# Attention probabilities scaled by the reciprocal of their sum before they are turned

### Which function is being tuned?

```python
def masked_softmax(scores, mask):
    s = jnp.where(mask, scores, -jnp.inf)
    lse = jax.nn.logsumexp(s, axis=-1, keepdims=True)
    return jnp.exp(s - lse), lse[..., 0]

# neighbourhood attention; the dilated one has the same form per branch
scores = einsum('bhrcqe,bhrcke->bhrcqk', qg, kg) * (hd ** -0.5) + bias
p, _ = masked_softmax(scores, col_ok)
out = einsum('bhrcqk,bhrcke->bhrcqe', p, vg)
```

### What does the change do?

ScalarE gets a second pass over the probabilities of each unit, a copy scaled by the reciprocal of the sum, after VectorE has taken that reciprocal, now one unit at a time; TensorE turns a unit after this pass. The spreading copy on GpSimd and the turning of reciprocals on TensorE are gone. On VectorE the second addition and the multiplication become one addition per head into YB, which moves ahead of the next unit's low parts, and the reciprocal of unit u+1 stands after the mask of unit u+2. On ScalarE the order is exponential of u+1, other work of unit u, scaling pass of u+1.

```diff
--- before.py
+++ after.py
@@ -517,7 +517,6 @@
         STAT = place("STAT", [P, 16], offset=base + 97920)
         NM, SM, NM_NEAR, CW = STAT[:, 0:4], STAT[:, 4:8], STAT[:, 8:12], STAT[:, 12:15]
         YS = place("YS", [P, 2, P], offset=base + 97984)
-        RC = place("RC", [P, 2, HD], offset=base + 99008)
 
 
         MH = [place(f"MH{c}", [P, KT, n], F32R, offset=SCRATCH + KT * t0 * 4) for c, (t0, n) in enumerate(OCHUNKS)]
@@ -625,10 +624,9 @@
         s_ptl = sem("ptl")
         s_pv = sem("pv")
         s_inverse = sem("inverse")
-        s_recip = sem("recip")
+        s_normed = sem("normed")
         s_across = sem("across")
         s_summed = sem("summed")
-        s_rb = sem("rb")
         s_yb = sem("yb")
         s_edge = sem("edge")
         s_tap = sem("tap")
@@ -1311,15 +1309,6 @@
                     nc.gpsimd.tensor_tensor(own, own, RS[:, span(c)], ALU.mult) \
                         .then_inc(s_scaled_y, SCALED_Y.step((L, j, c)))
 
-            def spread_inverse(pair):
-
-                pool.wait_ge(s_inverse, pair + 1)
-                if pair:
-                    pool.wait_ge(s_rb, pair)
-                a = 2 * (pair % 2)
-                nc.gpsimd.tensor_copy(RC[:, :, :], SM[:, a:a + 2].unsqueeze(2).to_broadcast([P, 2, HD])) \
-                    .then_inc(s_recip, 1)
-
             def mixed_low(L, c, m):
                 b0, b1 = MIXED_PIECES[m]
                 pool.wait_ge(s_mhi, MIXED[L, c, m])
@@ -1341,8 +1330,6 @@
                     if b in (0, LAST):
                         scale_gate(L, b // 2)
                     for u in range(NU):
-                        if u % 2:
-                            spread_inverse(NP * (BLOCKS * L + b) + u // 2)
                         if (b, u) in ((0, 7), (2, 7), (4, 9)):
                             scale_taps(L, b // 2)
                         if u in SPLIT_BESIDE[b]:
@@ -1553,6 +1540,13 @@
                                          scale=-1.0, bias=NM[:, u % 4:u % 4 + 1],
                                          accum_out=SM[:, u % 4:u % 4 + 1]).then_inc(s_exped, 1)
 
+                def norm(u):
+
+                    nkt = units[u][3]
+                    act.wait_ge(s_inverse, first + u + 1)
+                    nc.scalar.activation(PR[:, u % 2, 0:nkt * P], PR[:, u % 2, 0:nkt * P], ACT.Copy,
+                                         scale=SM[:, u % 4:u % 4 + 1]).then_inc(s_normed, 1)
+
                 def across(pair):
 
                     act.wait_ge(s_pv, NP * nb + pair + 1)
@@ -1563,6 +1557,7 @@
                 if L and b == 0:
                     split(L, "q", 0, 1)
                 exp(0)
+                norm(0)
                 split_v(nb, slice(4, None))
                 for u in range(NU):
                     if u and u % 2 == 0:
@@ -1575,6 +1570,8 @@
                     if u + 1 < NU:
                         exp(u + 1)
                     with_unit(u)
+                    if u + 1 < NU:
+                        norm(u + 1)
                 across(NP - 1)
 
             def store_block(L, b):
@@ -2352,32 +2349,34 @@
                     ps = PS[0:HD, Y_BANK, :].rearrange("p (h m q) -> p h m q", h=2, m=2)
                     nc.vector.tensor_tensor(YS[0:HD, :, :], ps[:, :, 1, :], YS[0:HD, :, :], ALU.add) \
                         .then_inc(s_summed, 1)
-                    dve.wait_ge(s_summed, 2 * (NP * nb + pair) + 1)
-                    nc.vector.tensor_tensor(YS[0:HD, :, :], ps[:, :, 0, :], YS[0:HD, :, :], ALU.add) \
-                        .then_inc(s_summed, 1)
-
                 def y(pair):
 
                     i = units[2 * pair][0]
                     if pair == 0 and b:
                         dve.wait_ge(s_yout, 16 * (4 * L + b))
-                    dve.wait_ge(s_summed, 2 * (NP * nb + pair + 1))
-                    dve.wait_ge(s_rb, NP * nb + pair + 1)
+                    dve.wait_ge(s_summed, NP * nb + pair + 1)
+                    ps = PS[0:HD, Y_BANK, :].rearrange("p (h m q) -> p h m q", h=2, m=2)
                     for h in range(2):
                         own = slice(HD * h, HD * h + HD)
                         to = stepped(YB, *half_of(i)) if b in DIL and i < 8 else YB[:, i * P:(i + 1) * P]
-                        nc.vector.tensor_tensor(to[own, :], PS[own, Y_BANK, 0:P], YS[0:HD, h, :],
-                                                ALU.mult).then_inc(s_yb, 1)
+                        nc.vector.tensor_tensor(to[own, :], ps[:, h, 0, :], YS[0:HD, h, :],
+                                                ALU.add).then_inc(s_yb, 1)
+
+                def inverse(u):
+
+                    n = u % 4
+                    dve.wait_ge(s_exped, first + u + 1)
+                    nc.vector.reciprocal(SM[:, n:n + 1], SM[:, n:n + 1]).then_inc(s_inverse, 1)
 
                 mask(0)
                 mask(1)
+                inverse(0)
                 drain(*last_cover)
                 split_v(nb, slice(4, None))
                 for u in range(NU):
-                    if u > 1 and u % 2:
-                        y(u // 2 - 1)
                     if u and u % 2 == 0:
                         add_parts(u // 2 - 1)
+                        y(u // 2 - 1)
                     for g, (a, n) in enumerate(quads(units[u][3])):
                         dve.wait_ge(s_pth, tp + starts[u] + g + 1)
                         high = PT[u % 2][:, 0, a:a + n, :].rearrange("p t q -> p (t q)")
@@ -2387,10 +2386,8 @@
                             .then_inc(s_ptl, 1)
                     if u + 2 < NU:
                         mask(u + 2)
-                    if u % 2:
-                        a = u % 4 - 1
-                        dve.wait_ge(s_exped, first + u + 1)
-                        nc.vector.reciprocal(SM[:, a:a + 2], SM[:, a:a + 2]).then_inc(s_inverse, 1)
+                    if u + 1 < NU:
+                        inverse(u + 1)
                     with_unit(u)
                 add_parts(NP - 1)
                 y(NP - 1)
@@ -2790,7 +2787,7 @@
                 def turn(u):
 
                     i, h, k0, nkt = units[u]
-                    pe.wait_ge(s_exped, first + u + 1)
+                    pe.wait_ge(s_normed, first + u + 1)
                     if u:
                         pe.wait_ge(s_ptl, tp + starts[u])
                     else:
@@ -2817,13 +2814,6 @@
                                                     values_of(b, i, k0, a, h), PT[h][:, :, a, :],
                                                     start=a == 0, stop=a == nkt - 1)
                     last.then_inc(s_pv, 1)
-
-                def spread_recip(pair):
-
-                    pe.wait_ge(s_recip, NP * nb + pair + 1)
-                    pe.wait_ge(s_summed, 2 * (NP * nb + pair + 1))
-                    nc.tensor.transpose(PS[:, Y_BANK, 0:P], RC[:, :, :].rearrange("p h d -> p (h d)"), ident) \
-                        .then_inc(s_rb, 1)
 
                 steps, holder = fill_steps(L, b), (L,) + COVER[b] + (2,)
 
@@ -2858,8 +2848,6 @@
                     if b == LAST and u in (NU - 3, NU - 2):
                         pe.wait_ge(s_masked, NU * nb + NU - 1)
                         output_group(L, 0, 0, range(2) if u == NU - 3 else range(2, 4))
-                    if u and u % 2 == 0:
-                        spread_recip(u // 2 - 1)
                 if b != LAST:
                     cover(L, b + 1, 0, range(4))
                 else:
@@ -2869,7 +2857,6 @@
                     cover(L, b + 1, 0, range(4, KT))
                 else:
                     output_group(L, 0, 0, range(4, KT))
-                spread_recip(NP - 1)
 
             def output_group(L, c, i, ts):
 
```

### What did one profiled run look like?

How to read it: one execution, slowest core, us unless ns; L and a number is a source line. 1 busy time by engine, 2 the same in 40 slices (tenths; PEclk the granted TensorE clock), 3 DMA queues, 4 the chain that set the end, 5 groups by cost and what they waited for, 6 DMA issues and landing times.

```text
span 2996.6 us, 50970 instructions
## 1 busy us (share of the span) xinstructions
PE 2972.1 (99%) x19620; PEld 2815.1 (94%) x19620; DVE 2023.7 (68%) x3735; ACT 1240.7 (41%) x2401; POOL 935.1 (31%) x762
## 2 busy tenths in 40 slices
PE   9999999999999999999999999999999999999998
PEld 8888888999999999999988888889999999999998
DVE  7867766388844447687888777573886444485786
ACT  5433444544422225444554344444543222254442
POOL 1211211665532225001542111127555222360013
PEclk9999999999999999999999999999999999999999
DMA  4111011333222225644531110122332222257345
GB/s 158 45 55 56 22 40 57 116 106 111 95 72 69 70 73 196 211 140 152 183 104 51 50 58 18 43 66 101 120 117 91 74 69 69 78 179 249 100 146 200
DMA packets 151568, 300.32 MB, mean 100 GB/s; under 512 B 16288, under 2 KB 74272, under 8 KB 151072
## 3 DMA queue, kind: packets, MB, share of 16 engines
q1 hardware_dynamic: 148336, 288.00, 29.0%
q10 hardware_dynamic: 2992, 9.05, 0.8%
HBM read 231.45 MB, written 57.67 MB: 96 GB/s over the span
## 4 chain that ended last, share of the span: by engine, by line
PE 92%; DVE 4%; POOL 1%; issue 1%; ACT 1%; DMA 0%; SPq 0%; POOLq 0%; DVEq 0%; ACTq 0%
PE PS L2664 27%; PE PS L2666 26%; PE PS L2665 26%; PE PS L2785 4%; PE PS L2816 4%; PE PS L2800 3%; PE PS L2702 1%; POOL OSS L1238 1%; PE PS L2760 1%; DVE ACCUM L1987 0%; PE PS L2825 0%; DMA ACCUM<-xt 0%; DVE GL L2071 0%; PE PS L2709 0%; ACT GH L1622 0%
## 5 line engine op out<-in xcount | busy, mean ns | idle before, releaser
L2664 PE MATMUL PS<-XH,WH 128*128 128x512 f32 (+1 forms) x1152 | 432.4, 375 | 3.5 <-DVE XL L2231 0.8
L2666 PE MATMUL PS<-XH,WL 128*128 128x512 f32 (+1 forms) x1152 | 409.6, 356 | 0.0
L2665 PE MATMUL PS<-XL,WH 128*128 128x512 f32 (+1 forms) x1152 | 407.9, 354 | 0.0
L1266 POOL TENSOR_TENSOR GL<-GR,GH 128x512 fp32r<-128x512 f32 x186 | 251.9, 1367 | 366.1 <-ACT GH L1615 304.1
L2664 PE MATMUL PS<-DHH,DWH 128*128 128x384 f32 (+1 forms) x1056 | 328.3, 311 | 0.0
L2666 PE MATMUL PS<-DHH,DWL 128*128 128x384 f32 (+1 forms) x1056 | 326.6, 309 | 0.0
L2665 PE MATMUL PS<-DHL,DWH 128*128 128x384 f32 (+1 forms) x1056 | 325.8, 309 | 0.0
L2664 PEld LDWEIGHTS PS<-XH,WH 128*128 128x128 f32 x1152 | 217.2, 189 | 53.9 <-issue 19.6
L2666 PEld LDWEIGHTS PS<-XH,WL 128*128 128x128 f32 x1152 | 217.1, 188 | 32.8
L2665 PEld LDWEIGHTS PS<-XL,WH 128*128 128x128 f32 x1152 | 217.9, 189 | 24.4
L2665 PE MATMUL PS<-CL0T,GH 128*128 128x384 f32 x704 | 238.4, 339 | 0.0
(11 more groups left out here) (242 smaller groups left out, 8349.3 us busy)
## 6 DMA issues: line engine op xcount, KB each, us to landing
GR<-w_gu SPq DMA_DIRECT2D x62, 768.0 KB, 4.2
RAW<-w_in SPq DMA_DIRECT2D x48, 512.0 KB, 3.5
DHR<-hidden SPq DMA_DIRECT2D x66, 320.0 KB, 4.4
DWR<-w_down SPq DMA_DIRECT2D x66, 256.0 KB, 3.9
S3B<-w_down SPq DMA_DIRECT2D x66, 256.0 KB, 3.5
GR<-w_gu SPq DMA_DIRECT2D x62, 256.0 KB, 2.5
T3B<-hidden SPq DMA_DIRECT2D x44, 320.0 KB, 4.1
hidden<-S1T SPq DMA_DIRECT2D x44, 192.0 KB, 1.9
```

What stands on the lines that cost most here:

```text
L1266: nc.gpsimd.tensor_tensor(GL[v % 2][:, m, :, :], GR[v % 2][:, m, :, :], GH[v % 2][:, m, :, :].bitcast(F32), ALU.subtract).then_inc(s_wlo_r ...
L2664: nc.tensor.matmul(out, wh, xh, start=first, stop=False, skip_group_check=reopened)
L2665: nc.tensor.matmul(out, wh, xl, start=False, stop=False, skip_group_check=reopened)
L2666: return nc.tensor.matmul(out, wl, xh, start=False, stop=last, skip_group_check=reopened)
```

### How long did it take before?

| what | value |
| --- | --- |
| time, median of 3 | 2999.99 us |
| span of the profiled execution | 2996.6 us |
| TensorE matmul busy | 2972.1 us (99%), x19620 |
| VectorE busy | 2023.7 us (68%) |
| ScalarE busy | 1240.7 us (41%) |
| GpSimd busy | 935.1 us (31%) |
| L1552, exponential, x200 | mean 799 ns (0.94 us at 768 keys, 0.83 at 640, 0.72 at 512) |
| L2393, reciprocal on VectorE | 0.16 us |
| L2369, product into YB, one head, x100 in layer 0 | mean 335 ns |
| L1320, copy that spreads reciprocals on GpSimd, x100 | mean 319 ns |
| L2825, turning of the spread reciprocals on TensorE, x100 | median 270 ns |

### What happened to the run time?

New time over old: 1.0288, so slower.

The changed kernel takes 3086.7 us (median of 4 runs, 3083.9 to 3089.9) against 3000.1 us before: a ratio of 1.0288 (95% interval 1.0273 to 1.0303). It is slower by 87 us.

A forecast was written before the change was run, and what follows sets the result against it. TensorE was taken to set the pace; waits of 43 us a layer, 86 for two, less 10 for transposes and some 14 for VectorE catching up, gave plus 62: 3062 us, range 3028 to 3096.

The forecast's parts named there:

- TensorE bounds, so waits are lost in full: Whole kernel: TensorE, busy 2972.1 of 2996.6 us, sets the pace; whatever makes it wait is lost in full.
- Where the waits are and what they sum to: TensorE's waits before turning a unit's probabilities: 43 us a layer, 86 for two, some 14 off as VectorE catches up.
- A unit with a short fill: Neighbourhood stretch: the unit turned at 423.94 us before would be ready at 425.4, a TensorE wait of 1.4 us.
- a unit beside rotary work: Blocks 0 and 1: rotary work makes VectorE late, pass near 215.2 us against turning at 213.43, a wait of 1.8 us.
- The three blocks with short fills: Blocks 2, 3 and 4: about 4 to 7 short units each, waiting 0.5 to 1.9 us, about 23 us a layer.
- The first two blocks: Blocks 0 and 1, full fills but rotary work: twelve places a layer at 1 to 1.5 us give 15 us.
- The 5 us for block starts and the rest: Start of each block, tap work and weight splits ahead of the pass on ScalarE: perhaps 5 us a layer.
- The 7 us off: Waits let VectorE catch up, which takes some 14 us off the loss of the two layers.
- The pass costs as much as the exponential: ScalarE's added scaling pass before turning is as long as the exponential, 0.7 to 0.95 us.
- A wait costs just its idle time: TensorE's new waits were counted in the sum at their length alone, 86 us for two layers before deductions.
- 100 transposes at 0.10 us give 10 us back: TensorE: 100 small transposes of reciprocals go, each delaying the next work by 0.10 us, about 10 us gained.
- The other side: TensorE late enough after fills to hide the chain in all but a few units: about 2991 us; chance of faster 0.05.

### Why was the prediction right, and where it was wrong?

The main cause of the loss is that a unit's probabilities now pass two more steps in series before TensorE may turn them: a reciprocal that VectorE reaches only after the next mask, and a ScalarE pass of 0.5 to 0.94 us. TensorE set the pace and had nothing else to do in its program order, so it idled 73.3 us ahead of the turning (the transposes of a unit's probabilities), in 74 of 200 units, where the kernel before had no such wait. With both steps taken out the kernel took 2997.9 us; with the pass alone 3015.1, with the reciprocals alone 3025.4, with both 3086.7; with both, but the reciprocal ahead of the mask, 3038.6.

- **TensorE bounds, so waits are lost in full: right.** Of a span longer by 87.3 us, 69.5 us are idle time of TensorE.
- **Where the waits are and what they sum to: right, the closeness in part luck.** The forecast, waits of 43 us a layer less 7 for VectorE catching up, is 72 us in all; 73.3 were measured. A unit with a short fill (the projection work that TensorE does between two turnings) was forecast to wait 1.4 us and waited 1.51; a unit beside rotary work 1.8, and waited 1.77. But the terms came out differently. The three blocks with short fills were put at 23 us a layer, from 4 to 7 units of each block at 0.5 to 1.9 us; layer 0 had 25.6 us, in 27 units with a mean of 0.95. Two of these stood behind a full fill, which was forecast to hide the chain. The first two blocks were put at 15 us, from 12 places at 1 to 1.5, and had 10.7, from 10. The 5 us for block starts and the rest were not seen as such: no block waited at its first turning. The 7 us off are a guess that no run measured apart.
- **The pass costs as much as the exponential: right.** It took 799 ns on average, 0.94 us at 768 keys. The Trainium skill, page "ScalarE: Activation LUTs", section "Rules for kernel authors", gives about 0.3 us for an ACTIVATE plus about 0.83 ns per element; an estimate by that page for 768 elements is 0.94 us, and the trace agrees.
- **A wait costs just its idle time: wrong.** The sum priced a wait at its idle time alone. Attention from its first turning to its last, in both layers together, is summed here for the kernel before, then the one with neither step, then the changed one (us in all, then each engine's busy time, then the mean of the two layers):

```profile
sum 949.39, PE 945.73 PEld 812.59 DVE 690.28 ACT 423.58 POOL 190.52; mean PE 472.86 PEld 406.30 DVE 345.14 ACT 211.79 POOL 95.26
sum 945.79, PE 938.09 PEld 801.55 DVE 650.12 ACT 423.92 POOL 160.63; mean PE 469.05 PEld 400.78 DVE 325.06 ACT 211.96 POOL 80.31
sum 1034.83, PE 959.54 PEld 805.79 DVE 662.96 ACT 578.72 POOL 160.29; mean PE 479.77 PEld 402.89 DVE 331.48 ACT 289.36 POOL 80.15
```

  Against the kernel with neither step the changed one has 67.6 us more idle time there and 21.4 us more busy time, for the same TensorE instructions; over the whole span it is 66.0 and 23.8 us. One part of it shows in the rows. In the stream a matmul of 256 columns starts 0.12 us after the one before it (448.63 and 448.75 us in the changed kernel), though each is shown with 0.28 us: they overlap. Ahead of a wait nothing overlaps the last one, and its whole length counts as busy: 0.16 us more, which the idle time does not hold. Added up from the timelines over the turnings that waited, this gives 12.0 us in the changed kernel (74 waits), where the other runs gave 6.2 with the reciprocals alone (38 waits; 6.0 more busy time measured), 6.2 with the pass alone (38 waits, one of them for low parts; 6.8 measured), 8.8 with the reciprocal ahead of the mask (54 waits; 8.6 measured) and 1.3 with neither (8 waits, for low parts).
- **The clock was left out of the sum.** In attention the changed kernel's granted clock was 0.50 in five places, from 148, 537, 1796, 2066 and 2076 us, 17 us in all; in no other run did it fall during attention. Matmuls of 512 columns started 0.43 us apart at 0.50 (at 538 us) and 0.23 apart at 1.00 (at 540 us). By that the five stretches cost an estimated 8.5 us. With the waits' part, 12.0 less 1.3, this is 19 of the 21.4 us; the rest stays open. Four executions of the changed kernel go the same way, from a span of 3081.9 us at a mean clock of 0.996 to 3087.9 at 0.993. These rows (columns: TensorE, its weight loads, VectorE, ScalarE, GpSimd busy; granted clock; DMA share; GB/s) show one case, behind a wait of 1.54 us that ended at 2065.2:

```profile
2064.00:2066.00 2.00, 0.81 (x6) 0.81 (x7) 0.27 (x3) 0.95 (x2) 0.00 (x0) 0.96 0.00 0
2066.00:2068.00 2.00, 2.00 (x6) 1.54 (x6) 1.49 (x3) 1.45 (x4) 0.00 (x0) 0.50 0.00 0
2068.00:2070.00 2.00, 2.00 (x8) 1.59 (x7) 0.21 (x3) 0.83 (x1) 0.00 (x0) 0.69 0.00 0
2070.00:2072.00 2.00, 2.00 (x19) 1.79 (x17) 0.78 (x2) 0.44 (x2) 0.00 (x0) 1.00 0.00 0
```

  TensorE idled 1.2 of the two microseconds from 2064, and from 2066 the clock was 0.50, that is 1.2 GHz, until about 2069; from 2070 it was 1.00, 2.4 GHz, again. The Trainium skill, page "TensorE: Matmul & The Clock Gate", section "HAM oscillation — how this bites in real kernels", tells of a kernel in which TensorE waits for DMA between groups of matmuls and comes back at the lower clock each time, so that the change of clock is paid over and over. The trace agrees in that a lower clock followed waits; here it followed five of the 74, and these were 1.51 to 1.89 us long, where that page's are about 3 to 5 us.
- **100 transposes at 0.10 us give 10 us back: nearly so in attention, but not in the time.** With both new steps out, and the transposes gone, TensorE was busy 7.6 us less in attention (938.1 against 945.7), although 8 new waits add 1.3 us of busy time by the reckoning above. Over the span it was busy only 6.0 us less: near the end, from 2968.6 us, the granted clock was low for one stretch more than before, an estimated 1.7 us. And it was idle 3.5 us more (28.0 against 24.5), of which 3.1 us are waits of the turning for low parts; VectorE now makes the output sums ahead of them. The time was not measurably different from before (ratio 0.9994, 0.9985 to 1.0003).
- **The other side** (TensorE late enough for the chain to hide, about 2991 us) did not come about: TensorE had no slack in 74 of 200 units.

In one account: the forecast was 72 us more idle time and 10 us less busy time, plus 62. Measured on the profiled spans were 69.5 us more idle and 17.8 us more busy time, plus 87.3. The idle time was 2.5 us under the forecast. The busy time was 27.8 us over it: 4.0 because it fell by 6.0 us and not 10 with the transposes gone, and 23.8 with the chain added, most of it from what each wait adds beyond its idle time and from the lower clock.

### What carries over to other kernels?

Before adding a step between a producer and the engine that sets the pace, measure from the trace how long that engine can stay away, unit by unit, and lay the whole chain beside it, with every instruction that stands ahead in program order: two steps that cost 17 and 27 us alone cost 89 us in series. A tiny instruction behind a long one in program order can be most of the cost; moving a 0.16 us reciprocal ahead of a mask gave back 48 us. Price each new wait of the busiest engine above its idle time; here it was 0.16 us a wait, and in the kernel with the most waits the lower clock came on top, so that the added busy time was a third of the added idle time.

### What did the runs show of the hardware?

TensorE's busy time grew with its waits, at an unchanged instruction list: from 2966.1 us with no waits for the new steps, to 2972.9 with 37 of them, 2972.1 with 38, 2974.7 with 54 and 2989.9 with 74. Up to 54 waits this is close to 0.16 us each, the part of the last matmul (0.28 us long, the next one due after 0.12) that nothing overlaps. The step to 74 is out of line, and only that kernel shows a lower mean granted clock, 0.994 against 0.997 and 0.998.

The granted clock fell to 0.50, 1.2 GHz, within 1.3 us of the start of work after waits of 1.88, 1.54, 1.89, 1.54 and 1.51 us (at 148, 537, 1796, 2066 and 2076 us). It stayed at 1.00, 2.4 GHz, after other waits of that length and after the longest, 2.42 us, which ended at 1783 us. With the pass alone a wait of 2.4 us, and with the reciprocal ahead of the mask one of 2.0 us, brought no fall either. The length of one wait thus does not tell whether the clock falls; what does, these runs do not show.
